# Six raw weight buffers instead of seven, and padded rows for the 272-column operands

### What does this kernel compute?

```python
for layer in range(DEPTH):
    xn = rmsnorm(h, norm_mix_g[layer])
    proj = xn @ w_in[layer]                 # q | k | v | pooling channels
    a = chunk_window_attention(q, k, v, attn_sinks[layer])
    p = multiscale_pool(u, pool_w[layer], pool_scale[layer])
    h = h + jnp.concatenate([a, p], axis=-1) @ w_out[layer]
    xn = rmsnorm(h, norm_ffn_g[layer])
    f = swiglu(xn, ...) if layer % 2 == 0 else moe_swiglu(xn, ...)   # 8 experts, top 2, D_FF 3584
    h = h + f
return rmsnorm(h[:, N_META:], final_norm_g)
```

### What was edited?

The ring of raw groups has six buffers instead of seven. With the freed memory, the rows of `xn_hi`, `xn_lo`, `mix_hi` and `mix_lo` become 288 elements long (1152 bytes), of which 272 are used, and they start 64 bytes past a multiple of 128; `ff_hi` and `ff_lo` have had that layout and keep it. Some spacers and small buffers move so that other operands keep their offsets.

```diff
-RAW = 7
+RAW = 6
...
-        sb("space1", [P, 112])
...
-            sq, xn_hi, xn_lo = (r1.enter_context(nc.sbuf_tensor(n, [P, KT, L], t))
-                                for n, t in (("sq", F32), ("xn_hi", F32R), ("xn_lo", F32R)))
+            sq = r1.enter_context(nc.sbuf_tensor("sq", [P, KT, L], F32))
+            xn_hi, xn_lo = (r1.enter_context(nc.sbuf_tensor(n, [P, KT, ROW], F32R))[:, :, 0:L]
+                            for n in ("xn_hi", "xn_lo"))
...
-        sb("region1", [P, 3 * KT * L])
+        sb("region1", [P, KT * (L + 2 * ROW)])
...
-            mix_hi = r("mix_hi", [P, KT, L], F32R)
-            mix_lo = r("mix_lo", [P, KT, L], F32R)
+            mix_hi = r("mix_hi", [P, KT, ROW], F32R)[:, :, 0:L]
+            mix_lo = r("mix_lo", [P, KT, ROW], F32R)[:, :, 0:L]
...
-            r2.enter_context(nc.sbuf_tensor("space4", [P, 16], F32))
             ff_hi = r2.enter_context(nc.sbuf_tensor("ff_hi", [P, 4, 2, ROW], F32R))[:, :, :, 0:L]
...
+            r("space2", [P, 112])
             xg_hi = r("xg_hi", [P, KT, 2 * P], F32R)
...
+            e_silu = r("e_silu", [P, 512])
+            e_h = r("e_h", [P, 512])
+
+            ht_hi = r("ht_hi", [P, 2, 4, P], F32R)
+            ht_lo = r("ht_lo", [P, 2, 4, P], F32R)
             slot_info = r("slot_info", [P, 3])
...
-            e_silu = r("e_silu", [P, 512])
-            e_h = r("e_h", [P, 512])
-
-            r("space2", [P, 96])
-            ht_hi = r("ht_hi", [P, 2, 4, P], F32R)
-            ht_lo = r("ht_lo", [P, 2, 4, P], F32R)
```

### What does the profiler show before the change?

How to read it: one execution, slowest core, us unless ns; L and a number is a source line. 1 busy time by engine, 2 the same in 40 slices (tenths; PEclk the granted TensorE clock), 3 DMA queues, 4 the chain that set the end, 5 groups by cost and what they waited for, 6 DMA issues and landing times.

```text
span 1412.6 us, 21173 instructions
## 1 busy us (share of the span) xinstructions
PE 1397.7 (99%) x7844; PEld 1212.7 (86%) x7844; DVE 1140.5 (81%) x992; ACT 935.1 (66%) x813; POOL 35.3 (3%) x56
## 2 busy tenths in 40 slices
PE   8999999999999999999999999999999999999997
PEld 7899999999888888888888888888888888888886
DVE  7776655557768888898898888888889888888987
ACT  6564333335457777776877777777777777777775
POOL 4000000000001000000000000000000000000000
PEclk9999999999999999999999999999999999999999
DMA  9334544454425999999999999999999989999993
GB/s 363 148 120 170 183 169 171 174 179 150 157 83 220 368 364 377 386 367 380 337 365 389 354 398 370 369 340 375 378 367 388 373 341 370 370 371 380 369 381 135
DMA packets 61328, 425.50 MB, mean 301 GB/s; under 512 B 7360, under 2 KB 7360, under 8 KB 10816
## 3 DMA queue, kind: packets, MB, share of 16 engines
q1 hardware_dynamic: 59968, 419.59, 77.6%
q0 software_dynamic: 1280, 4.72, 1.5%
HBM read 418.51 MB, written 5.77 MB: 300 GB/s over the span
## 4 chain that ended last, share of the span: by engine, by line
PE 95%; DVE 2%; ACT 2%; issue 1%; DMA 1%; SPq 0%; DVEq 0%; ACTq 0%
PE bank L519 30%; PE bank L521 29%; PE bank L520 29%; PE bank L926 2%; PE bank L857 1%; PE bank L696 1%; ACT w_hi L983 1%; DVE w_lo L1317 1%; PE bank L679 1%; DMA raw<-w_mix 1%; PE bank L668 0%; ACT prob L1024 0%; PE bank L864 0%; PE bank L799 0%; PE bank L962 0%
## 5 line engine op out<-in xcount | busy, mean ns | idle before, releaser
L1317 DVE TENSOR_TENSOR w_lo<-raw,w_hi 128x2048 fp32r<-128x2048 f32 x394 | 896.3, 2290 | 183.7 <-ACT w_hi L983 183.4
L983 ACT ACTIVATE w_hi<-raw 128x2048 fp32r<-128x2048 f32 x394 | 753.9, 1916 | 143.2 <-PE bank L521 142.2
L519 PE MATMUL bank<-w_hi,xg_hi 128*128 128x512 f32 x896 | 354.3, 395 | 0.0
L521 PE MATMUL bank<-w_hi,xg_lo 128*128 128x512 f32 x896 | 349.4, 390 | 0.0
L520 PE MATMUL bank<-w_lo,xg_hi 128*128 128x512 f32 x896 | 348.7, 389 | 0.0
L521 PEld LDWEIGHTS bank<-w_hi,xg_lo 128*128 128x128 f32 x896 | 168.1, 188 | 36.0
L520 PEld LDWEIGHTS bank<-w_lo,xg_hi 128*128 128x128 f32 x896 | 168.5, 188 | 33.5
L519 PEld LDWEIGHTS bank<-w_hi,xg_hi 128*128 128x128 f32 x896 | 168.3, 188 | 33.1
L519 PE MATMUL bank<-xn_hi,w_hi 128*128 128x272 f32 (+1 forms) x608 | 178.3, 293 | 1.3 <-DVE w_lo L1485 1.0
L519 PE MATMUL bank<-w_hi,ht_hi 128*128 128x512 f32 x448 | 176.3, 394 | 0.0
L521 PE MATMUL bank<-xn_hi,w_lo 128*128 128x272 f32 (+1 forms) x608 | 175.6, 289 | 0.0
(11 more groups left out here) (201 smaller groups left out, 1194.5 us busy)
## 6 DMA issues: line engine op xcount, KB each, us to landing
raw<-w_moe SPq DMA_DIRECT2D x336, 1024.0 KB, 7.3
raw<-w_ffn SPq DMA_DIRECT2D x42, 1024.0 KB, 4.8
raw<-w_mix SPq DMA_DIRECT2D x16, 1024.0 KB, 6.0
h_t<-x_t SPq DMA_DIRECT2D x4, 272.0 KB, 5.1
raw<-w_mix SPq DMA_DIRECT2D x4, 256.0 KB, 5.6
raw<-w_mix SPq DMA_DIRECT2D x2, 512.0 KB, 7.6
acc<-h_tok POOLq DMA_DIRECT2D x1, 1024.0 KB, 11.1
h_tok<-acc SPq DMA_DIRECT2D x1, 1024.0 KB, 8.3
```

Of the source, the lines that this page charges most:

```text
L519: pe.matmul(o, a_hi, b_hi, start=start, stop=False)
L521: return pe.matmul(o, a_lo, b_hi, start=False, stop=stop)
L983: act.activation(w_hi[:, g % SPLIT, :], raw[:, g % RAW, :], ACT.Copy).then_inc(hi_ready, 1)
L1317: dve.tensor_tensor(w_lo[:, g % SPLIT, :], raw[:, g % RAW, :], w_hi[:, g % SPLIT, :].bitcast(F32), ALU.subtract).then_inc(lo_ready, 1)
```

### How fast was the old version?

| | |
|---|---|
| median of 3 runs | 1414.44 us (1414.04 to 1416.42) |
| the profiled execution | 1414.45 us, span 1412.6 us |
| PE busy | 1397.7 us (99%) |
| DVE busy | 1140.5 us (81%) |
| ACT busy | 935.1 us (66%) |
| chain that ended last | PE 95%, DVE 2%, ACT 2% |
| loads of expert weights | 336 of 1 MB, median 7.3 us from issue to landing |

### What was predicted before the run?

TensorE was taken to bound the kernel where the change acts. 1920 matmuls at 0.8 ns saved 1.5 us, 0.1 us came back in layer 1, and the shorter ring cost nothing: 1413.0 us, range 1411.0 to 1415.6.

### Did it help?

About level: a run takes 0.13% less time than it did.

The changed kernel took 1413.74 us in the median of 20 runs (1412.47 to 1414.39), the kernel before 1415.28 us (1414.01 to 1417.05). The ratio is 0.9987, with a 95% interval of 0.9981 to 0.9993: faster by 1.5 us by the medians, 0.13%.

A forecast was written before the change was run, and what follows sets the result against it.

The forecast's parts named there:

- The size of the step: Dense layer before: xn matmuls 126.1 ns each, ff matmuls 125.3; padding was to give 0.8 ns a matmul.
- the forecast sum: TensorE path: 3 x 576 matmuls on xn and 3 x 64 on mix, 1920 x 0.8 ns = 1.5 us saved.
- the 256-column matmuls of layer 1: Layer 1, 96 on xn and 192 on mix: losing the 64-byte offset at 0.4 ns gives 0.1 us back.
- The shorter ring: Mostly in the experts: six groups give a load about 13 us, slowest landing 10.4 us; no group comes late.
- The rival: Eight experts each lose about 0.6 us of PE to a late group: 1417.7 us; 12% for slower by over 0.2%.
- lose the offset: Layer 1's 256-column matmuls started 64 bytes into the row and no longer do; priced at 0.4 ns, 0.1 us back.

### Why was the prediction right?

**The main cause.** The gain is a shorter step, from one matmul's start to the next, of the matmuls that read xn in the dense layer: 126.1 ns with packed rows, 125.2 ns with the rows of the change, on 1344 matmuls, nearly all on TensorE without a gap, 1.2 us of the 1.5 us by which the medians differ. With the ring of six alone and packed rows the step stayed at 126.0 ns and the time at 0.9997 of the kernel before. The profiles begin unevenly, so times are compared from the first sum of squares, at 21.5 to 24.8 us, to the end. Across ten kernels with different layouts this time rises with the step: 1388.8 us at 124.5 ns, 1389.6 at 125.2, 1391.0 at 126.1, 1391.8 at 126.7. The step isn't all of it: another kernel at 126.6 ns needed 1391.3 us.

**The size of the step.** It was forecast as 0.8 ns from xn against ff inside the trace of before, and measured as 0.9 ns; xn came to within 0.2 ns of what ff has. Over all 1920 matmuls of 272 columns on xn and mix the forecast sum was 1.5 us. The trace doesn't spread the saving so evenly: of 1.4 us from the first sum of squares to the end, 1.2 lie in the dense layer and 0.1 ahead of it, and the first 48 xn matmuls of layer 1 gained nothing, as packed rows had a step of 124.8 ns there already. The 0.8 ns was thus too much for the 576 matmuls outside the dense layer and a little too small inside it. Against the sum, 0.1 us was priced for the 256-column matmuls of layer 1, which now start elsewhere: there the three matmuls of a mix row went from 373.6 to 375.3 ns (mean of 53), 0.6 ns each and 0.16 us if all 288 lost as much. 1413.0 us was forecast, 1413.74 measured; the kernel before, too, had a median 0.8 us higher in the longer series, and the difference of the two was forecast as 1.4 us and measured as 1.5.

**The shorter ring.** The forecast was that with six groups a load has about 13 us until ScalarE needs it, against landings of up to 10.4 us, and that no group is late. With the ring of six alone and packed rows, the kernel took 1414.65 us against 1415.20, ratio 0.9997 (0.9988 to 1.0006); the slowest landing in the experts was 10.8 us and every wait ahead of a split was for TensorE or ScalarE. The rival, late groups in each expert that bring the time to 1417.7 us, didn't occur. The 13 us were somewhat too many: in the traces with six groups a load of the experts had 12.4 us from its issue to its ScalarE pass in the median and 11.4 at least. The closest one landed 1.8 us ahead of its pass with the ring alone and 2.2 us in the kernel after, against 5.8 us with seven groups. A ring of five wasn't tried.

**The step that was wrong in its reason.** The prediction took a start 64 past a multiple of 128 as the good place, and let the 256-column matmuls "lose the offset", that is, priced a start that isn't 64 past as the slower one. With the padded rows on multiples of 128 the step was 125.5 ns, more than half of the gain; with rows 1280 bytes apart, all 64 past a multiple of 128, it was 126.7 ns, worse than packed. The size of the step came out right, as it was read from ff, which had the whole layout, and the rows of xn were given the same whole: the distance of 1152 bytes, the start, and a distance between the high and the low half that is a multiple of 256. The first of these alone isn't enough either: with the same rows and the halves another 128 bytes apart the step went to 126.6 ns and the ratio to 1.0010.

**What stays open.** The layout of the rows changes the step, but why isn't shown, and no rule made beforehand held. One that fits the blocks of 96 xn matmuls behind ff matmuls in all ten kernels was found only afterwards: the step is 126.6 to 126.7 ns where each matmul's row starts at the same place modulo 256 as that of the second one before it, 126.0 to 126.1 where two in three of them differ by 64, and 124.5 to 125.5 where two in three differ by 128. No run was made to test it, and the same traces contradict it elsewhere: in the first unbroken stretch of the dense layer the rows of the change with halves another 128 bytes apart took 125.5 ns instead of 126.6, rows 1216 bytes apart 125.6 instead of 126.1, and at the start of layer 1 packed rows took 124.8. So something besides the starts has a part in it, and no run here shows what.

### What carries over to other kernels?

When one engine is busy throughout, a difference of 0.8 ns between two operands of the same shape in one trace is a forecast worth making: times the number of matmuls, it gave 1.5 us of 1414, and the medians differed by 1.5, though part of the matmuls counted gained less. Copy the whole layout of the fast operand, for the part of it that seems to be the reason may not be; here a layout that kept the offset of 64 and changed the distance of the rows was slower than no padding. Here a buffer ring could be shortened without a loss that the runs show: in the trace every split waited for another engine and never for a transfer, and the time left to a load, 11.4 us at least, stayed above the longest landing, 10.8 us.

### What did the runs show of the hardware?

With the granted clock at 1.00, matmuls of 272 columns in `float32r`, each with a weight load of its own, followed each other at 124.5 to 126.7 ns, and in the blocks behind ff matmuls which of these it was went with the bytes in SBUF at which the moving rows start. The Trainium skill, in "TensorE: Matmul & The Clock Gate", section "Back-to-back issue gap", puts the gap of an isolated matmul at N / 2.4 + 2.5 ns and says that in a stream of weight loads and matmuls both set the spacing; for 272 columns the formula gives an estimate of 115.8 ns. The steps measured here are 9 to 11 ns longer. The Trainium skill, in "Advanced Engine Details and Errata", section "SBUF Cachelines", says that consecutive accesses to one 16-byte line run at full speed. All starts and distances here are multiples of 16 bytes, so that rule alone makes no difference between the layouts, and the measured steps differ by 2.2 ns.

When starts 64 and 192 past a multiple of 256 alternated from matmul to matmul, the steps behind ff matmuls alternated between 121 and 132 ns, with a mean of 126.6, no better than when all starts were alike; in another stretch of the same trace the same rows gave 125.5 ns and no such alternation. And the first sum of squares came between 21.5 and 24.8 us in executions of kernels that do the same products up to there, so that a single pair of profiles (spans of 1412.5 and 1412.6 us) hid a gain of 1.4 us.
